# Attention's decay terms: one product over 40 stacked rows in place of two or three over 8 rows

**Profiler page.** How to read it: one execution, slowest core, us unless ns; L and a number is a source line. 1 busy time by engine, 2 the same in 40 slices (tenths; PEclk the granted TensorE clock), 3 DMA queues, 4 the chain that set the end, 5 groups by cost and what they waited for, 6 DMA issues and landing times. The chain is left out here.

```text
span 2392.6 us, 31216 instructions
## 1 busy us (share of the span) xinstructions
PE 2213.8 (93%) x12223; PEld 1997.4 (83%) x12223; DVE 1363.1 (57%) x2879; ACT 427.2 (18%) x1201; POOL 900.8 (38%) x810
## 2 busy tenths in 40 slices
PE   7899998969999999989989999999866998999994
PEld 5559998969999999984557775999865998999994
DVE  1537577759985555541032223547776998554447
ACT  1401211136630000000011110121102663000000
POOL 2001544467763343300121000145445877333332
PEclk9899999989999999999967678999988999999997
DMA  6230887778889999962432015058868787999995
GB/s 203 99 133 29 321 320 298 272 260 268 270 287 409 409 408 408 409 241 85 146 135 83 18 71 193 1 220 336 339 241 301 260 286 266 409 409 409 409 409 213
DMA packets 180386, 615.06 MB, mean 257 GB/s; under 512 B 19860, under 2 KB 21908, under 8 KB 179984
## 3 DMA queue, kind: packets, MB, share of 16 engines
q1 hardware_dynamic: 101392, 327.75, 36.4%
q0 software_dynamic: 78848, 285.31, 32.1%
HBM read 608.77 MB, written 4.22 MB: 256 GB/s over the span
## 5 line engine op out<-in xcount | busy, mean ns | idle before, releaser
L844 PE MATMUL bank<-x_transposed,expert_rows 128*128 128x208 f32 (+1 forms) x4096 | 714.0, 334 | 0.0
L873 PE MATMUL bank<-act,expert_rows 128*128 128x208 f32 (+1 forms) x4096 | 697.8, 334 | 11.6 <-DVE act L1535 11.6
L873 PEld LDWEIGHTS bank<-act,expert_rows 128*128 128x128 f32 x4096 | 696.7, 191 | 12.5 <-DVE act L1535 11.9
L844 PEld LDWEIGHTS bank<-x_transposed,expert_rows 128*128 128x128 f32 x4096 | 695.5, 191 | 0.4 <-issue 0.2
L1487 DVE SCALAR_TENSOR_TENSOR x_nat<-gathered_rows,gather_w,x_nat 128x1024 f32<-128x1024 f32 x256 | 328.9, 1285 | 294.6 <-DMA gathered_rows<-peer_v,gather_idx 293.7
L1479 DVE CUSTOM_DVE_ANT_0 gathered_rows<-gathered_rows,x_nat 128x1024 f32<-128x1024 f32 x256 | 328.8, 1295 | 202.3 <-DMA gathered_rows<-peer_u,gather_idx 201.9
L642 POOL DMA_INDIRECT gathered_rows<-peer_v,gather_idx x256 | 242.9, 949 | 389.3 <-DVE x_nat L1487 364.9
L642 POOL DMA_INDIRECT gathered_rows<-peer_u,gather_idx x256 | 266.6, 1042 | 233.2 <-DVE u_dot_x L1479 134.5
L627 POOL TENSOR_TENSOR hit<-hit,top_idx_f 128x1024 f32<-128x1024 f32 (+2 forms) x24 | 58.4, 2432 | 485.5 <-DVE hit L1452 485.4
L648 POOL TENSOR_TENSOR hot_a<-hot_a,slots_t 128x512 f32<-128x512 f32 x100 | 176.6, 1767 | 57.6 <-DVE hot_a L1525 57.5
L815 PE MATMUL bank<-x_transposed,peer_w_q 128*128 128x128 f32 (+2 forms) x1024 | 148.0, 305 | 3.7 <-ACT x_transposed L1014 3.7
(11 more groups left out here) (242 smaller groups left out, 1783.1 us busy)
## 6 DMA issues: line engine op xcount, KB each, us to landing
expert_rows<-peer_u_t SPq DMA_DIRECT2D x256, 512.0 KB, 5.2
expert_rows<-peer_v SPq DMA_DIRECT2D x256, 512.0 KB, 8.0
peer_w_q<-peer_w_q SPq DMA_DIRECT2D x8, 2048.0 KB, 17.3
fox_w_in<-fox_w_in SPq DMA_DIRECT2D x6, 2048.0 KB, 8.5
rg_w_in<-rg_w_in SPq DMA_DIRECT2D x4, 2048.0 KB, 17.6
rg_w_out<-rg_w_out SPq DMA_DIRECT2D x1, 4096.0 KB, 12.8
gathered_rows<-peer_u,gather_idx POOLq DMA_INDIRECT x256, 6.9
gathered_rows<-peer_v,gather_idx POOLq DMA_INDIRECT x256, 11.2
```

The source lines that it names most:

```text
L844: last = pe.matmul(ps(name, 128, 0, TDS[layer]), lhsT=EXP[slot][:, c * 128:c * 128 + 128], rhs=XT[:, c, N0:N0 + TDS[layer]], start=c == 0, ...
L873: last = pe.matmul(ps(name, 128, 0, TDS[layer]), lhsT=EXP[slot][:, c * 128:c * 128 + 128], rhs=ACTS[:, b, 0:TDS[layer]], start=b == 0, sto ...
```

**Timings so far.**

- time, median of three runs: 2393.4 us (2392.13 to 2394.02)
- profiled execution, its own time: 2394.62 us
- its span: 2392.6 us
- TensorE busy (share of the span): 2213.8 us (93%)
- VectorE, ScalarE, GpSimd busy: 1363.1, 427.2, 900.8 us
- first item's scores start: 1221.28 us
- last value product of the last sample item starts: 1442.01 us
- idle of TensorE before its last transposes, ended by VectorE's `y_t`: 19.00 us (from the start at 2374.22 us)
- idle of GpSimd before the first cache gather at 1162.55 us: 81.65 us

**Computes.**

```python
def fox_attend(qb, cq, qpos, kk, vv, ck, kpos):
    s = jnp.einsum('bqhd,bkhd->bhqk', qb, kk).astype(jnp.float32) * ATTN_SCALE
    s = s + jnp.transpose(cq, (0, 2, 1))[..., :, None] - jnp.transpose(ck, (0, 2, 1))[..., None, :]
    s = jnp.where(kpos[None, :] <= qpos[:, None], s, -jnp.inf)
    p = jax.nn.softmax(s, axis=-1).astype(vv.dtype)
    return jnp.einsum('bhqk,bkhd->bqhd', p, vv)
```

**Modification.** The key sums go to partitions 32 to 39 and stand over ones (sample) or a head selector (prompt) on partitions 0 to 7; the query sums go to the partitions 0 to 7 of the other operand, over a negated selector or ones. The rows 8 to 31 are filled: zeros in one operand, ones in the other. One product over 40 rows then gives both terms. VectorE writes the sums to their places, the negated selector, a broadcast copy of the new keys' sums and, behind `c_ready`, a product that puts each head's negated sums in its place, which releases the prompt items through a semaphore of its own. GpSimd fills four tiles more and one fewer.

```diff
--- before.py
+++ after.py
@@ -89,6 +89,8 @@
 CSLOTS = 4
 TLAG, OLAG = 2, 4
 NP = 3
+DK0 = 32
+DROWS = DK0 + H
 
 ITEMS = [item for n in range(H) for item in (("s", n, 0), ("p", n, 0), ("p", n, 1), ("p", n, 2))]
 SAMPLE = [ITEMS.index(("s", b, 0)) for b in range(DB)]
@@ -326,21 +328,20 @@
     PTS = place("probs_t_s", [128, 2, 3, NS], cell=b)
     LFN = place("logf_nat", [TT, NT, H], cell=b)
     QM = place("q_masked", [128, 2, H * (NS + 1)], cell=b)
-    CS = place("c_sample", [H, DB, PAST + DS], cell=b)
+    DPK = place("decay_prompt_k", [DROWS, H, TP], cell=b)
     assert b[0] <= RB0
     c = [RC0]
     KC = place("cache_k_t", [128, 2, H, NKEYS], cell=c)
     PS = place("probs_s", [NS, NP, NKEYS], cell=c)
     PP = place("probs", [TT, NP, T], cell=c)
     ONES = place("ones", [H, NKEYS], cell=c)
-    CP = place("c_prompt", [H, TP], cell=c)
-    NCP = place("c_prompt_neg", [H, TP], cell=c)
+    DPQ = place("decay_prompt_q", [DROWS, TP], cell=c)
+    DK = place("decay_sample_k", [DROWS, DB, NKEYS], cell=c)
     MASKC = place("causal", [TT, TT], cell=c)
     MASKS = place("causal_s", [NS, DB, NS], cell=c)
     CSN = place("c_new", [H, NS], cell=c)
     SEL = place("head_sel", [H, NS], cell=c)
-    NSEL = place("head_sel_neg", [H, NS], cell=c)
-    CQ = place("c_query", [H, DB, NS], cell=c)
+    DQ = place("decay_sample_q", [DROWS, DB, NS], cell=c)
     NMX = place("neg_max", [TT, NP], cell=c)
     SUMS = place("sums", [TT, NP], cell=c)
     RSUM = place("inv_sums", [TT, NP], cell=c)
@@ -391,7 +392,7 @@
 
     f_in, f_exp, f_u, f_ln, f_ready, c_ready, kc_new = (
         sem(x) for x in ("f_in", "f_exp", "f_u", "f_ln", "f_ready", "c_ready", "kc_new"))
-    cq_ready = sem("cq_ready")
+    cq_ready, cp_ready = sem("cq_ready"), sem("cp_ready")
     q_masked, nmax_ready, probs_exp, probs_ready = (
         sem(x) for x in ("q_masked", "nmax_ready", "probs_exp", "probs_ready"))
 
@@ -685,8 +686,11 @@
         steps.add(g.memset(MASKC[:, :], 0.0))
         steps.add(g.memset(MASKS[:, :, :], 0.0))
         steps.add(g.memset(SEL[:, :], 1.0))
-        steps.add(g.memset(NSEL[:, :], -1.0))
         steps.add(g.memset(ONES[:, :], 1.0))
+        steps.add(g.memset(DK[:, :, :], 1.0))
+        steps.add(g.memset(DQ[:, :, :], 0.0))
+        steps.add(g.memset(DPQ[:, :], 1.0))
+        steps.add(g.memset(DPK[:, :, :], 0.0))
         steps.add(g.memset(QM[:, :, :], 0.0))
         steps.add(g.memset(PP[:, :, 0:NS], 0.0))
         steps.wait()
@@ -702,8 +706,8 @@
                                   base=0, pattern=[[0, DB], [0, DB], [-H, DS]], channel_multiplier=1))
         steps.add(g.affine_select(out=SEL[:, :], in_=SEL[:, :], compare_op=ALU.is_equal, fill=0.0,
                                   base=0, pattern=[[0, DS], [-1, H]], channel_multiplier=1))
-        steps.add(g.affine_select(out=NSEL[:, :], in_=NSEL[:, :], compare_op=ALU.is_equal, fill=0.0,
-                                  base=0, pattern=[[0, DS], [-1, H]], channel_multiplier=1))
+        steps.add(g.affine_select(out=DPK[0:H, :, :], in_=DPK[0:H, :, :], compare_op=ALU.not_equal, fill=1.0,
+                                  base=0, pattern=[[-1, H], [0, TP]], channel_multiplier=1))
         steps.wait()
         g.sem_inc(consts_ready, 1)
 
@@ -724,8 +728,8 @@
 
         g.wait_ge(c_ready, 1)
         for bb in range(DB):
-            ins = g.tensor_tensor(CQ[:, bb, :].rearrange("p (s h) -> p s h", h=H), SEL[:, :].rearrange("p (s h) -> p s h", h=H),
-                                  CS[:, bb, PAST:PAST + DS].unsqueeze(2).to_broadcast([H, DS, H]), ALU.mult)
+            ins = g.tensor_tensor(DQ[0:H, bb, :].rearrange("p (s h) -> p s h", h=H), SEL[:, :].rearrange("p (s h) -> p s h", h=H),
+                                  CSN[:, bb * DS:(bb + 1) * DS].unsqueeze(2).to_broadcast([H, DS, H]), ALU.mult)
         ins.then_inc(cq_ready, 1)
         for bb in range(CSLOTS, DB):
             pages(bb)
@@ -939,10 +943,9 @@
             name = ("S", n)
             if kind == "p":
                 nq, nk, q0 = QROWS[t], KEYS[t], QCOL[t]
-                pick = IDENT[0:H, x:x + 1]
+                pe.wait_ge(cp_ready, 1)
                 product(name, nq, [(QF[:, x, q0:q0 + nq], KF[:, x, NS:NS + nk]),
-                                   (CP[:, q0 - NS:q0 - NS + nq], pick.to_broadcast([H, nk])),
-                                   (pick.to_broadcast([H, nq]), NCP[:, 0:nk])])
+                                   (DPQ[:, q0 - NS:q0 - NS + nq], DPK[:, x, 0:nk])])
                 return
             for j in range(4):
                 moved(pe, ("kc", x, j))
@@ -950,9 +953,7 @@
             pe.wait_ge(q_masked, x + 1)
             pe.wait_ge(kc_new, 1)
             begin(pe, name)
-            pe.matmul(ps(name, NS, 0, NKEYS), lhsT=CQ[:, x, :], rhs=ONES[:, :], start=True, stop=False)
-            pe.matmul(ps(name, NS, 0, PAST), lhsT=NSEL[:, :], rhs=CS[:, x, 0:PAST], start=False, stop=False)
-            pe.matmul(ps(name, NS, PAST, NKEYS), lhsT=NSEL[:, :], rhs=CSN[:, :], start=False, stop=False)
+            pe.matmul(ps(name, NS, 0, NKEYS), lhsT=DQ[:, x, :], rhs=DK[:, x, :], start=True, stop=False)
             for h in range(H):
                 last = pe.matmul(ps(name, NS, 0, NKEYS), lhsT=QM[:, x % 2, h * NS:(h + 1) * NS], rhs=KC[:, x % 2, h, :],
                                  start=False, stop=h == H - 1)
@@ -1615,11 +1616,15 @@
             moved(v, ("lpT", j))
         steps.wait()
         for bb in range(DB):
-            steps.add(v.tensor_tensor_scan(CS[:, bb, :], ONES[:, 0:PAST + DS], LPX[:, bb, :], 0.0, ALU.mult, ALU.add))
-        steps.add(v.tensor_tensor_scan(CP[:, :], ONES[:, 0:TP], LF[6][:, NS:T], 0.0, ALU.mult, ALU.add))
+            steps.add(v.tensor_tensor_scan(DK[DK0:DROWS, bb, 0:PAST + DS], ONES[:, 0:PAST + DS], LPX[:, bb, :], 0.0, ALU.mult, ALU.add))
+        steps.add(v.tensor_tensor_scan(DPQ[0:H, :], ONES[:, 0:TP], LF[6][:, NS:T], 0.0, ALU.mult, ALU.add))
+        steps.add(v.tensor_scalar(DQ[DK0:DROWS, :, :], SEL[:, :].unsqueeze(1).to_broadcast([H, DB, NS]), -1.0, None, ALU.mult))
         steps.wait()
-        steps.add(v.tensor_copy(CSN[:, :].rearrange("p (b t) -> p b t", b=DB), CS[:, :, PAST:PAST + DS]))
-        v.tensor_scalar(NCP[:, :], CP[:, :], -1.0, None, ALU.mult).then_inc(c_ready, 1)
+        steps.add(v.tensor_copy(CSN[:, :].rearrange("p (b t) -> p b t", b=DB), DK[DK0:DROWS, :, PAST:PAST + DS]))
+        steps.wait()
+        v.tensor_copy(DK[DK0:DROWS, :, PAST:NKEYS], CSN[:, :].unsqueeze(1).to_broadcast([H, DB, NS])).then_inc(c_ready, 1)
+        v.scalar_tensor_tensor(out=DPK[DK0:DROWS, :, :], in0=DPQ[0:H, :].unsqueeze(1).to_broadcast([H, H, TP]), scalar=-1.0,
+                               in1=DPK[0:H, :, :], op0=ALU.mult, op1=ALU.mult).then_inc(cp_ready, 1)
 
         moved(v, ("lfT",))
         for i in range(NT):
```

**After the run.** Change in run time: -1.3%.

The kernel takes 2361.81 us after the change (median of four runs, 2359.36 to 2363.68) and 2393.57 us before it: a ratio of 0.9868, 95% interval 0.9851 to 0.9885. That is 31.8 us less where 15 were forecast, and outside the range. The profiled execution took 2363.68 us with a span of 2361.7 us, 30.9 us under the span of before.

The account below looks back on a forecast made before the run. TensorE was taken to bound attention. Removing 18.5 us of products, less some 1.0 us before the release, gave 17.5 us net; with half of a 5 us clock loss, 15 us less: 2378.5 us, range 2373 to 2386.

Parts of the forecast that it names:

- The bound: In attention TensorE sets the length: busy 77.48 of 78 us in the window from 1222 us.
- The work removed: Decay products dropped in attention: 9.6 us from sample items and some 9 us from prompt items, together 18.5 us.
- forty rows in place of eight: In attention's decay products, more rows change neither the columns streamed nor, as expected, the time.
- the clock may take 5 us back: In sample items, if the climb to 2.4 GHz follows time, not work, 5 us less gain; half put in.
- The way to slower: Fewer columns between tiny value products keep 1.2 GHz longer, costing 24 us: about 2400 us; chance of slower 0.03.
- The release: VectorE work before TensorE's release: negated selector, broadcast copy and one more wait, some 1.0 us on the path.
- the product over 8x2176 elements: Added VectorE operation, some 2.3 us, coming behind the release of TensorE and therefore hidden.
- all of the gain: After attention, layer 1's experts and the last stretch shift with its end, so the whole gain reaches the end.

**Why the prediction was wrong in size.**

**What was measured, and its main cause.** The kernel became 31.8 us faster (2393.57 to 2361.81 us), where 15 us and a time of 2378.5 us were forecast. Attention, where TensorE is busy 99% of the time before and 98% after, shrank from 226.4 to 192.2 us. Of these 34.2 us only 10.3 are work; 23.9 come from TensorE's clock, which spent 89.8 us at 1.2 GHz in place of 137.6. The better clock comes mostly from replacing products over 8 rows, and not from the columns saved. With all removed columns put back as zero-weight products over 40 rows, the kernel took 2376.3 us, 19.5 us under the kernel before on the same chip, with the same number of matrix instructions and the same work (157.2 us against 157.6). That is 17.4 of the 23.9 us of clock; the other 6.5 came only when the columns went too (102.8 to 89.8 us at 1.2 GHz). With those same added products over 8 rows the kernel took 2389.1 us on another chip, where the kernel before took 2395.4. Attention grew by 13.3 us between these two profiles: 8.3 are clock, and 4.9 are work that mixing 40 and 8 rows costs, which the kernel before did not have. So the runs show that the rows of the small products move the clock. That they account for all of the 17.4 us is not shown. The broadcast operands of before went with them and the added weights are zeros, and whether it is the number of rows or the changes between row numbers that counts was not tried.

**The bound was right.** TensorE was held to set the length of attention, and it did: it was busy 189.11 of 192.20 us after the change.

**The work removed was over-priced.** The prediction took 9.6 us for the sample items, from starts at 1.2 GHz, and 9 us for the prompt items, from busy times that mix two clocks: 18.5 us. At 2.4 GHz the work removed is 10.3 us; at the mean clock of before, 0.696, it is 14.8 us. The forecast gain of 15 us was therefore made of too much work and too little clock.

**The step that failed was the clock.** The prediction said that forty rows in place of eight change neither the columns nor the time. That holds for the single product over 320 columns (760 and 762 ns) and fails for the stretch: after the change the mean clock was 0.766. It also said that the clock may take 5 us back, and put half of it in. The term had the wrong sign: the clock gave 23.9 us, 17.4 of them with the columns unchanged and 40 rows throughout. The trace of before held a hint. Its high stretches lasted about 14 us in five heads and 6 to 7 in three, and two of the short ones ended while prompt items with 8-row products ran. The hint was no more than that, since the long ones held the same products. A mean of 0.72 over 78 us hides both.

**The way to slower did not come here, and its outcome is real.** It said that fewer columns between the tiny value products keep the clock at 1.2 GHz longer, with a time of about 2400 us. With the sample items changed alone, such an outcome came: 5.8 us less work, 16.5 us more at 1.2 GHz, and 2400.9 us against 2395.9. That the missing columns were the cause is not shown. With the prompt items changed alone the kernel took 2369.1 us, and the sample change on top of that lowered the time at 1.2 GHz, from 98.9 to 89.8 us.

**The release was sized well.** It was put at 1.0 us later and measured 0.8 us, the idle time of TensorE before it going from 8.72 to 9.53 us; the product over 8x2176 elements was put at 2.3 us and took 2.41 us, hidden.

**Not all of the gain reached the end.** The output projection starts 35.1 us earlier (1447.7 to 1412.6 us), 0.9 us of it from before attention began; the span ends 30.9 us earlier. By the last query product of layer 1 the lead is 33.7 us, by VectorE's last scaling in the expert products 30.8 us. What gave back these 4 us was not isolated. In the eight profiles of this case the part from the start of the output projection to the end took 948.3 to 949.1 us in the three kernels with a single decay product in each sample item, and 940.9 to 944.9 us in the five with three. So it goes with the sample items, whatever the lead; why is open.

The Trainium skill bears on this in "TensorE: Matmul & The Clock Gate", section "Part 1: The HAM clock gate": the clock is gated by how busy TensorE has been of late, and has two levels, 1.2 and 2.4 GHz. The trace agrees on the levels (0.50 and 1.00). Its section "HAM oscillation — how this bites in real kernels" lays a clock that swings to gaps in which TensorE idles. Here the measurement differs: TensorE was busy for 27.00 of 27.00 us from 1341.5 us on and had 0.50 throughout. Gaps do not explain that fall.

**What to carry to other kernels.**

Where TensorE's clock swings, split a stretch into work at 2.4 GHz and time at 1.2 GHz before pricing a change; a mean clock, and busy times that mix both, mis-size it. A product over few rows may cost little itself and much through the clock of all around it. Try stacking small contractions (sums over few rows) into one product over more rows, in the part of the stretch that runs at 2.4 GHz first. And time partial versions: in the prompt items alone this change took 26.8 us off, in the sample items alone it made the kernel 5.0 us slower.

**What the runs showed of the hardware.**

- TensorE's clock stood at 1.2 GHz with the engine 100% busy for 27 us. With the same columns and instructions it spent 137.6 us of attention there with small products over 8 rows, and 102.8 us with them over 40 rows. Why 40 rows help here, and how few would do, was not tried.
- Widening 192 value products (384 matmul instructions) from 8 to 64 columns did not keep the clock up: 132.1 us at 1.2 GHz in the kernel before with it, in its fastest run, and 137.6 without.
- At 2.4 GHz and 192 columns, a product over 8 rows behind one over 40 started 0.52 us after it, and one over 40 rows 0.43 us. From such a product to the transposes over 64 rows behind it took 0.52 us with 8 rows and 0.32 us with 40. With such changes in every item, the work of attention grew by 4.9 us.
